# A decoder layer with 32 experts: the residual's products and the second biases placed after the second expert's first matrix

**Profiler page.** How to read it: one execution, slowest core, us unless ns; L and a number is a source line. 1 busy time by engine, 2 the same in 40 slices (tenths; PEclk the granted TensorE clock), 3 DMA queues, 4 the chain that set the end, 5 groups by cost and what they waited for, 6 DMA issues and landing times.

```text
span 1255.6 us, 17307 instructions
## 1 busy us (share of the span) xinstructions
PE 1236.1 (98%) x7095; PEld 583.5 (46%) x7095; DVE 293.3 (23%) x692; ACT 226.7 (18%) x429; POOL 92.7 (7%) x190
## 2 busy tenths in 40 slices
PE   9999999999999999999999999999999999999997
PEld 5447888888534333343433334343433434343422
DVE  5976126313221011110101021010101111010101
ACT  3315447600211111010111111010111111010101
POOL 1394800000200000000000000000000000000000
PEclk9999999999999999999999999999999999999999
DMA  8832428266899999999999999999999999999996
GB/s 286 287 134 85 156 45 307 77 268 234 354 395 419 430 424 430 425 430 426 429 426 428 426 429 426 429 426 425 428 426 429 425 430 427 428 426 428 426 428 262
DMA packets 68175, 452.63 MB, mean 361 GB/s; under 512 B 15894, under 2 KB 18024, under 8 KB 39336
## 3 DMA queue, kind: packets, MB, share of 16 engines
q1 hardware_dynamic: 67664, 451.52, 87.8%
q10 hardware_dynamic: 472, 0.57, 0.1%
HBM read 448.79 MB, written 1.05 MB: 358 GB/s over the span
## 4 chain that ended last, share of the span: by engine, by line
PE 84%; DMA 8%; SPq 5%; ACT 1%; DVE 1%; issue 1%; POOL 1%; ACTq 0%; DVEq 0%; POOLq 0%
PE ps L1497 31%; PE ps L1542 15%; PE ps L1242 10%; DMA arena<-in_w_mlp 7%; PE ps L1082 7%; PE ps L1456 4%; PE ps L1558 4%; PE ps L1523 2%; PE ps L1325 2%; PE ps L1511 2%; SPq L542 2%; SPq L545 2%; SPq L447 2%; PE ps L1107 1%; PE ps L1590 1%; PE ps L1067 1%
## 5 line engine op out<-in xcount | busy, mean ns | idle before, releaser
L1497 PE MATMUL ps<-arena 128*64 128x512 f32 x1928 | 440.1, 597 | 6.9 <-DMA arena<-in_w_mlp 6.9
L1497 PEld LDWEIGHTS ps<-arena 128*64 128x64 f32 x1928 | 131.2, 137 | 256.4 <-issue 245.5
L1542 PE MATMUL ps<-arena 128*64 128x512 f32 x1016 | 229.0, 597 | 1.8 <-DMA arena<-in_w_mlp 1.6
L2092 DVE TENSOR_SCALAR arena<-ps 128x512 f32<-128x512 f32 x32 | 22.1, 691 | 738.5 <-PE ps L1511 738.5
L1242 PE MATMUL ps<-arena 128*128 128x256 f32 x704 | 155.4, 380 | 0.4 <-ACT arena L830 0.3
L1242 PEld LDWEIGHTS ps<-arena 128*128 128x128 f32 x704 | 132.6, 190 | 21.0 <-issue 3.5
L1542 PEld LDWEIGHTS ps<-arena 128*64 128x64 f32 x1016 | 68.8, 136 | 147.7 <-issue 143.2
L1082 PE MATMUL ps<-arena 128*128 128x512 f32 x192 | 82.9, 592 | 0.0
L1456 PEld LDWEIGHTS ps<-arena 128*128 128x128 f32 x480 | 55.8, 191 | 24.3 <-issue 24.3
L957 ACT ACTIVATE arena<-arena 128x512 f32<-128x512 f32 x32 | 37.5, 1172 | 149.9 <-DVE arena L2092 149.9
L953 ACT COPY arena<-ps 128x512 f32<-128x512 f32 x32 | 18.8, 587 | 244.3 <-PE ps L1523 244.3
(11 more groups left out here) (218 smaller groups left out, 756.9 us busy)
## 6 DMA issues: line engine op xcount, KB each, us to landing
arena<-in_w_mlp SPq DMA_DIRECT2D x159, 2048.0 KB, 32.5
arena<-in_w_mlp SPq DMA_DIRECT2D x50, 1024.0 KB, 30.5
arena<-in_w_in SPq DMA_DIRECT2D x10, 2048.0 KB, 9.4
xres<-in_w_mlp SPq DMA_DIRECT2D x16, 1024.0 KB, 32.7
arena<-in_w_mem_kv SPq DMA_DIRECT2D x2, 2048.0 KB, 12.9
arena<-in_w_br_swa SPq DMA_DIRECT2D x2, 2048.0 KB, 12.0
arena<-in_w_out SPq DMA_DIRECT2D x2, 2048.0 KB, 8.5
arena<-in_w_br_ssm SPq DMA_DIRECT2D x1, 2048.0 KB, 7.5
```

The source lines that it names most:

```text
L1497: ins = mm(ps[SLOTS * h:SLOTS * h + SLOTS, H0 + n, :], hgT[:, k, SLOTS * par:SLOTS * par + SLOTS], w[:, 512 * q:512 * q + 512], start=(k = ...
L1542: ins = mm(ps[SLOTS * o:SLOTS * o + SLOTS, b, :], src[:, r, :], w[:, 512 * o:512 * o + 512], start=(r == 0), stop=(r == KD - 1), skip_grou ...
```

**Old kernel.**

| what | value |
|---|---|
| time, median of 3 runs (lowest to highest) | 1256.92 us (1256.39 to 1257.01) |
| the profiled execution: its time, its span | 1257.29 us, 1255.6 us |
| TensorE busy, VectorE, ScalarE | 98%, 23%, 18% of the span |
| main DMA queue | 451.52 MB, 87.8% of 16 engines' span |
| chain that ended last | PE 84%, DMA 8%, SyncE's queue 5% |
| SyncE's refill of ring slot 0 in two turns of the ring | at 411.17 and at 466.82 us, 55.65 us apart |
| vector engine: copy of the shares to `comb4` | 0.29 us |
| matmuls wait for weights, in all | L1497 6.9 us, L1542 1.6 us |

**Computes.**

```python
x = x + merged @ w_out[l]                                   # the residual, "xres" in the kernel
# t = rmsnorm(x), 256 tokens x 1024
logits = (t @ w_router + b_router)
top_vals, top_idx = lax.top_k(logits, TOP_K)                # 4 of 32
top_w = jax.nn.softmax(top_vals, axis=-1)
comb = jnp.sum(jax.nn.one_hot(top_idx, N_EXPERTS) * top_w[..., None], axis=1)   # the shares
for e in range(N_EXPERTS):
    hid = t @ w1[e] + b1[e]                                 # first matrix, 1024 x 2048
    x_glu = jnp.minimum(hid[:, ::2], SWIGLU_LIMIT)
    x_lin = jnp.clip(hid[:, 1::2], -SWIGLU_LIMIT, SWIGLU_LIMIT)
    act = x_glu * jax.nn.sigmoid(SWIGLU_ALPHA * x_glu) * (x_lin + 1.0)
    y = act @ w2[e] + b2[e]                                 # second matrix, 1024 x 1024
    out = out + comb[:, e:e + 1] * y
return x + out
```

**Modification.** The second half of the second gather, and the transposes of the weighted one-hots, move in expert 0's first matrix behind k = 3 (the gather stood behind k = 1, the transposes behind k = 6). The shares' transposition, the folds and the second biases move from within and behind expert 0's first matrix to behind expert 1's first matrix. The shares are transposed by four products of 32 shares each in place of two transposes of a fourfold copy, so the copy `comb4` is gone; ScalarE's copy of the transposed shares has half the columns and stands later in its order. SyncE waits for the fold, and loads unit 11's second half, four units later in its order.

```diff
-        comb4 = at(12, TT, 4, EXPERTS)
-        combT = at(23, SEQ)
+        combT = at(21, P)
...
             for u in range(UNITS + 1, 2 * UNITS):
-                if u == UNITS + W1_UNITS:
+                if u == UNITS + 2 * W1_UNITS:
                     sp.wait_ge(folded, 1)
                     feed_half(WHOLE + 1, 1)
...
                 def first_pair(i):
                     e = 2 * i
-                    if first_pass:
-                        act.wait_ge(combT_full, 1)
-                        nc.scalar.copy(combT[:, :], ps[:, YB, 0:SEQ]).then_inc(combT_ready, 1)
                     slots_transposed(i)
                     sigmoid(e, 0)
                     gather_half(i + 1, 0)
                     act_transposed(e, 0)
+                    if first_pass:
+                        act.wait_ge(combT_full, 1)
+                        nc.scalar.copy(combT[:, :], ps[:, YB, 0:P]).then_inc(combT_ready, 1)
                     sigmoid(e, 1)
...
-                        mm(acc[t][n], combT[rows, P * t:P * t + P], b2_sb[rows, :], start=False, stop=False,
+                        mm(acc[t][n], combT[rows, :], b2_sb[rows, :], start=False, stop=False,
                            skip_group_check=True)
...
                 pe.wait_ge(comb_ready, 1)
                 pe.wait_ge(gather_ready, 2)
                 for t in range(TT):
-                    ins = nc.tensor.transpose(ps[:, YB, P * t:P * t + P],
-                                              comb4[:, t, :, :].rearrange("p a b -> p (a b)"), ident[:, :])
+                    for n in range(2):
+                        lo = EXPERTS * (2 * t + n)
+                        ins = mm(ps[lo:lo + EXPERTS, YB, 0:P], comb[:, t, :], ident[:, :], start=True, stop=True,
+                                 skip_group_check=True)
                 ins.then_inc(combT_full, 1)
...
                         if first_pass:
-                            between |= {1: lambda: [first_gather(1, 1), pe.wait_ge(gather_ready, 1)],
-                                        4: comb_transposes}
+                            between = {1: lambda: pe.wait_ge(gather_ready, 1),
+                                       3: lambda: [first_gather(1, 1), slot_transposes(), pe.wait_ge(gather_ready, 2)]}
                         first_matrix(e, 0, not first_pass, between, x0)
+                        first_matrix(e, 1, True, {4: lambda: next_gather(0), 6: even_transposes}, x1)
                         if first_pass:
+                            comb_transposes()
                             fold(0)
                             fold(1)
                             second_biases()
-                        first_matrix(e, 1, True, {4: lambda: next_gather(0), 6: even_transposes}, x1)
                         second_matrix(e, 0, x0, {2: lambda: next_gather(1)})
...
                 link(V.tensor_tensor(comb[:, :, :], comb[:, :, :],
-                                     topw[:, :, 6:7].broadcast_to([P, TT, EXPERTS]), ALU.mult))
-                link(V.tensor_copy(comb4, comb[:, :, :].unsqueeze(2).broadcast_to([P, TT, 4, EXPERTS])),
-                     comb_ready, 1)
+                                     topw[:, :, 6:7].broadcast_to([P, TT, EXPERTS]), ALU.mult), comb_ready, 1)
```

**Outcome.** The edit hardly moved the run time (+0.34%).

The changed kernel took 1261.49 us (median of 8 runs, 1259.85 to 1263.31) against 1256.89 us of the kernel before (1256.39 to 1258.12): a ratio of 1.0034, 95% interval 1.0025 to 1.0042, so 4.6 us slower. The span of the profiled execution grew from 1255.6 to 1260.2 us.

What follows compares the result with a forecast made beforehand. A race between TensorE and the weight stream bounds the stage, the end set by when the stream becomes unbroken. Stream losses of 4 to 7 us less early gains, about 5 us, gave 1262.0 us, range 1258.5 to 1265.5.

Steps and rivals of the forecast that it cites:

- the end is set by when the stream of weights becomes unbroken: Expert stage: the end follows when the weight stream becomes unbroken, plus bytes over rate; TensorE counts only where it releases buffers late.
- the comparison of 59 us of stream with 55.65 us of TensorE per pair: Expert pairs: 25.2 MB of weights take 59 us at 426 GB/s, TensorE's pair repeats every 55.65 us, so the queue falls behind.
- TensorE idles about 3.1 us for the one-hots: First pair: the later gather's copy holds up ScalarE's exponential; one-hots end near 359.0 us, TensorE wants them at 355.9.
- TensorE idles about 1.4 us for the clamps that free the hidden banks: First pair: the folds had covered these clamps; with the folds moved, TensorE idles about 1.4 us.
- expert 1's first matrix starts where it started before: First pair: it starts at about 369.6 us, as before; the moved 5.3 us then delay the second matrix.
- the refill of unit 1 comes 1 us earlier: Weight stream, first pair: unit 1's buffer is refilled 1 us earlier than before the change.
- those of 2 and 3 come 3 to 4 us later: Weight stream, first pair: refills of units 2 and 3 come 3 to 4 us later, into a stream already not full.
- those of 8 and 9 about 5.3 us later: Weight stream: the moved 5.3 us of work delay the second matrix, and the refills of units 8 and 9 by that much.
- the sum behind the "about 5 us": Weight stream: it loses 4 to 7 us less what it gains early, about 5 us, and the end moves by it.
- the late half unit: Load into the residual's buffer (1.05 MB, 2.5 us): no longer fills the gap at 368 us, queues behind unit 19.
- the prediction's way to a faster kernel: First pair: exponential not late, units 1 to 3 freed 1 to 5 us earlier, 1254.5 us; faster by over 0.2% had chance 0.07.
- the 2.2 us that the stream lacked: Weight stream from 345 to 365 us: 2.2 us of streaming missing, filled if the kernel turned out faster.

**Why the prediction came out right, and where it did not.**

The prediction was 1262.0 us, slower, and 1261.49 us was measured. The main cause of the measured loss is the order on ScalarE. The change moved the second half of a gather two weight steps later on TensorE. ScalarE's copy of that gather stands ahead of the exponential of the routing shares, and the weighted one-hots, which TensorE now wants right behind the gather, need that exponential. TensorE idled 3.02 us for them, and the 32 matmuls behind this wait took 1.7 us more at a lower clock. With the exponential alone moved ahead of the copy, and all else as in the change, the kernel took 1256.90 us against 1256.83 us of before. The folds (the residual's products) and the second biases, which the title names, are not the main cause.

- That the end is set by when the stream of weights becomes unbroken: right within limits. The changed kernel moved 397 GB/s in the 100 us from 345 us on, where the kernel before moved 415; that is 4.2 us of streaming at 427 GB/s, and the time grew by 4.6 us. Two other executions of the same code up to that stage moved 418 and 419, so the gap is 18 to 22 GB/s, or 4.2 to 5.2 us. With 9.2 us of throwaway work added to TensorE's loops the kernel before took 1257.13 us against 1257.47 us, so TensorE's own time is not the limit. With 24.4 us added it took 13.4 us more: it has 9 to 11 us to spare over the whole stage, which is less than the comparison of 59 us of stream with 55.65 us of TensorE per pair suggests, and beyond that its own time does set the end.
- That TensorE idles about 3.1 us for the one-hots: 3.02 us, and the reason was the one given.
- That TensorE idles about 1.4 us for the clamps that free the hidden banks, since the folds no longer cover them: 1.41 us.
- That expert 1's first matrix starts where it started before, at about 369.6 us: 369.65 us, by luck. The execution of the kernel before began its experts 0.86 us later than the one of the changed kernel; counted from the first expert matmul, the matrix starts 0.9 us later. The low clock, 1.7 us, is in this and was not in the prediction.
- That the refill of unit 1 comes 1 us earlier, those of 2 and 3 come 3 to 4 us later, and those of 8 and 9 about 5.3 us later: counted from the first expert matmul 1.2 us earlier, 4.9 and 4.1 us later, and 6.0 us later. The directions are right; the late ones came later than forecast, since the low clock was not in the forecast.
- The step that failed is the sum behind the "about 5 us". It put the clock behind the wait at nothing, without a reason. The 32 matmuls that follow the wait took 8.78 us, and 7.09 us where the wait was gone, so the low clock cost TensorE 1.7 us; the granted clock was 0.81 to 0.85.
- The same sum counted the late folds by their wait of 1.4 us, by the late refills of units 8 and 9 and by the late half unit (unit 11's second half, loaded where the residual lay), with little set against them for what the stream gains early. With the gather and the transposes put back and all of that kept, the wait of 1.41 us included, the kernel took 1257.59 us, ratio 1.0007 (0.9998 to 1.0016); with the exponential ahead and all of that kept, no more than the kernel before. In both the first pair lasted 1.3 us longer on TensorE. The stream did lose where the prediction said, at 388 and 378 GB/s from 385 to 405 us against 420 before, but it had moved more up to 385 us, 421 and 428 GB/s against 400: expert 1's first matrix came 4 us earlier, and with it the refills of its units. (Other executions of the same code up to that stage moved 410 and 417 until 385 us and 414 and 403 from there, so part of both differences is scatter.) This filling of the gap was the prediction's way to a faster kernel, where the 2.2 us that the stream lacked would have given 1254.7 us by its own sum and not 1254.5; in these two kernels it made up for the late folds and no more.
- The two errors work against each other, one too little and one probably too much. That the total came within 0.5 us is in part luck.
- A delay of 3.28 us at the same place, made of work and without any wait, with the clock at 1.00, cost 2.3 us (ratio 1.0019, 1.0010 to 1.0028). So a delay of TensorE at this place counts for most of its length by itself. With the folds and second biases alone put back, the wait of 3.02 us was followed by a low clock that cost TensorE some 2.8 us, and the kernel took 1260.91 us, 4.1 us more than before. This agrees with a low clock that adds to the delay and is paid like it; it is argued and not shown, since no run has the wait at full clock.

What stays open: whether the late folds and the late half unit cost anything in the changed kernel. With the gather in its old place they cost -0.3 to 2.0 us, and with the exponential ahead all the moves together -1.5 to 0.8 us. But the costs need not add up: the first pair grew by 5.9, 5.8 and 3.4 us in the three slower kernels and their times by 1.1 to 1.7 us less, as if TensorE could be late by about a microsecond without loss. By this reading the wait of 1.41 us is free where it stands alone and may be paid where the wait of 3.02 us has used that up. The half unit was not moved alone.

**What to carry to other kernels.**

When a producer is moved later on one engine, read the order of every engine that consumes it: whatever stands behind the consuming instruction moves as well, even where it needs nothing from the producer. Where a stream of loads sets the end, ask of each wait which refill it holds back and whether the queue runs dry meanwhile; here 1.3 us more of TensorE's time in the first pair cost nothing clear of noise, and 3.4 us more cost 2.3 us at the end, 900 us later. And count with the clock behind a wait that you add, not only with the wait.

**What the runs showed of the hardware.**

After the wait of 3.02 us the granted clock of the ten microseconds from 355 us was 0.83 in the changed kernel and 0.66 in the changed kernel with folds and second biases put back. After the waits of 1.41 us the clock from 365 to 375 us stayed at 1.00. After a wait of 0.88 to 0.90 us, the one for the chosen experts ahead of the first gather, executions differ: in the profiled executions of the kernel before and of the one with a delay of 28 throwaway transposes in the first pair, 16 gather matmuls behind it took 3.59 and 3.56 us, in the other six 2.40 to 2.41 us. In TensorE's timeline of the kernel with the 28 transposes, where these 16 matmuls stand ahead of the added work:

```profile
344.43 0.18 PE L1393 MATMUL ps<-chosen,arena 128*128 128x32 bf16 x1
344.46 3.56 PE L1380 MATMUL ps<-arena 128*128 128x128 f32 x16
```

A single profile of such a spot is therefore worth 1.2 us either way, which is as much as the smaller terms of the sum above.

The stream of weights from HBM held 427 GB/s from 510 to 1136 us, with one core running. In the kernel before TensorE was busy 98% of the span and had 84% of the chain of waits, and still 9.2 us more of its work changed nothing that could be told from noise (ratio 0.9993, 0.9984 to 1.0002): a busy share near the whole does not make an engine the limit.
